# Encoder layer on eight cores: x tiles and weights on separate DMA queues, eight value groups ahead of the keys, last output tile in three parts

## What was changed

All x tiles are issued by SyncE: 0 to 2 at once, 3 once the first tile is scaled, 4 to 7 once the second half of vA has landed. GpSimd issues weights alone: vA in two halves at the start, kA and kvB behind the statistics of tile 5. LEAD becomes 8, three tiles are turned ahead of the first value group, and no value group stands between the first two key groups. Turning, scaling and squaring of later tiles get tables of their own. The broadcast gain is copied in two halves, and ScalarE makes a tiny square at the start. The last output tile is computed in parts of 512, 256 and 256 columns, each added and stored by itself.

```diff
-    LEAD = 5
-    FRONT = {e: e + LEAD for e in range(10)}
-    FRONT.update({11: 15, 13: 16, 15: 17, 17: 18, 19: 19})
+    LEAD = 8
+    V_AT = {e: e + 6 for e in range(2, 10)}
+    V_AT.update({11: 16, 13: 17, 15: 18, 17: 19})
+    XTURN_AT = {e: e + 7 for e in range(1, 10)}
+    XTURN_AT.update({11: 17, 13: 18, 15: 19})
+    XSCALE_AT = {e: e + 8 for e in range(9)}
+    XSCALE_AT.update({10: 17, 12: 18, 14: 19})
+    XSQ_AT = {0: (9,), 1: (10,), 2: (11,), 3: (12, 13)}
+    XSQ_AT.update({e: (e + 10,) for e in range(4, 10)})
+    LAST = [(6, 0, 512), (7, 512, 256), (4, 768, 256)]
...
 # TensorE
-            ins = PE.matmul(bank(half), lhsT=onesrow[:], rhs=grow[:, half * 512:(half + 1) * 512],
-                            start=True, stop=True)
-        ins.then_inc(s_gbc, 1)
-        x_turn(0)
+            PE.matmul(bank(half), lhsT=onesrow[:], rhs=grow[:, half * 512:(half + 1) * 512],
+                      start=True, stop=True).then_inc(s_gbc, 1)
+        for e in range(3):
+            x_turn(e)
         v_group(0)
-        x_turn(1)
-        for e in range(1, LEAD):
-            if e > 1:
+        x_turn(3)
+        v_group(1)
+        v_group(2)
+        for e in range(3, LEAD):
+            if e + 1 < LEAD:
                 x_turn(e + 1)
             v_group(e)
-            if e == 1:
-                x_turn(2)
         for e in range(NE):
-            if e in FRONT:
-                if FRONT[e] + 1 < NE:
-                    x_turn(FRONT[e] + 1)
-                v_group(FRONT[e])
+            if e in XTURN_AT:
+                x_turn(XTURN_AT[e])
+            if e in V_AT:
+                v_group(V_AT[e])
             if e >= 2:
                 turn(e - 2)
             k_group(e)
...
+                if tile == NT - 1:
+                    for piece, (bk, c0, w) in enumerate(LAST):
+                        if piece == 2:
+                            PE.wait_ge(s_fin, tile)
+                        for j in range(NFC):
+                            ins = PE.matmul(bank(bk)[:, 0:w], lhsT=uT[j][:, i * 128:(i + 1) * 128],
+                                            rhs=WD[j][:, c0:c0 + w], start=(j == 0), stop=(j == NFC - 1))
+                        ins.then_inc(s_dmm, 1)
+                    continue
...
 # VectorE
-        DVE.wait_ge(s_gbc, 1)
-        DVE.tensor_copy(out=gvec[:], in_=bank(0, 2)).then_inc(s_scale, 1)
+        for half in range(2):
+            DVE.wait_ge(s_gbc, half + 1)
+            ins = DVE.tensor_copy(out=gvec[:, half * 512:(half + 1) * 512], in_=bank(half))
+        ins.then_inc(s_scale, 1)
...
+                if tile == NT - 1:
+                    DVE.wait_ge(s_x2l[tile % 2], 16 * (tile // 2 + 1))
+                    for piece, (bk, c0, w) in enumerate(LAST):
+                        DVE.wait_ge(s_dmm, tile + 1 + piece)
+                        v = x2t[tile % 2][:, c0:c0 + w]
+                        DVE.tensor_tensor(out=v, in0=bank(bk)[:, 0:w], in1=v, op=ALU.add).then_inc(s_fin, 1)
+                    continue
...
 # ScalarE
+        ACT.wait_ge(s_scale, 1)
+        ACT.activation(out=early[:], in_=onesrow[0:1, 0:1], func=AF.Square)
         for e in range(4):
             x_square(e)
         for e in range(LEAD):
             v_copy(e)
-            x_square(e + 4)
+            if e < 4:
+                x_square(e + 4)
+            elif e == 6:
+                x_square(8)
...
 # GpSimd
-        load_x(0)
-        load_w("vA", 0, 2)
-        load_x(1)
-        load_w("vA", 1, 2)
         POOL.memset(identf[:], 0.0).then_inc(s_setp, 1)
...
         POOL.memset(mhalf[:], -0.5).then_inc(s_setp, 2)
-        for e in range(2, 4):
-            load_x(e)
+        load_w("vA", 0, 2)
+        load_w("vA", 1, 2)
...
-        x_rstd(0)
-        load_x(4)
-        load_x(5)
-        x_rstd(1)
+        for e in range(4):
+            x_rstd(e)
+        for e in range(2):
+            v_ones(e)
+        x_rstd(4)
+        x_rstd(5)
         load_w("kA")
-        load_x(6)
         load_w("kvB")
-        x_rstd(2)
-        x_rstd(3)
...
 # SyncE
         def x_load(e):
-            SP.wait_ge(s_hs, e - 4)
+            if e >= 8:
+                SP.wait_ge(s_hs, max(e - 7, 6))
             SP.dma_start(out=xt[e % 8][:], in_=xe[e * 128:(e + 1) * 128, :]).then_inc(s_xld[e % 8], 16)
...
         SP.dma_start(out=grow[:], in_=gmix).then_inc(s_gv, 16)
+        for e in range(3):
+            x_load(e)
         SP.dma_start(out=cst[:], in_=consts).then_inc(s_cst, 16)
-        x_load(7)
+        SP.wait_ge(s_hs, 1)
+        x_load(3)
+        SP.wait_ge(s_vA2, 16)
+        for e in range(4, 8):
+            x_load(e)
         for e in range(LEAD):
             v_store(e)
-            x_load(e + 8)
+            if e in (3, 4, 6, 7):
+                x_load({3: 8, 4: 9, 6: 10, 7: 11}[e])
         for e in range(NE):
-            if e in FRONT:
-                v_store(FRONT[e])
-                if FRONT[e] + 8 < NE:
-                    x_load(FRONT[e] + 8)
+            if e in V_AT:
+                v_store(V_AT[e])
+            if e + 12 < NE:
+                x_load(e + 12)
...
+        for piece, (_, c0, w) in enumerate(LAST):
+            SP.wait_ge(s_fin, NT + piece)
+            SP.dma_start(out=out[(NT - 1) * 128:, c0:c0 + w], in_=x2t[1][:, c0:c0 + w]).then_inc(s_ost[1], 16)
```

More of the change, by code:

```diff
@@ L130, in build_program @@
     qsB = at("qsB", [128, 1], F32, SM + 32)
+    early = at("early", [1, 1], F32, SM + 64)
     sinkexp = at("sinkexp", [128, 8], F32, SM + 96)
@@ L268, in build_program @@
     KAv = KAT[:].rearrange("p a (k b x c) -> p a k b x c", b=8, x=2, c=16)
-    NXP = 7
     VONES = (0, 1, 5, 6, 18, 19)
@@ L513, in branch @@
             if u == 0:
-                PE.wait_ge(s_xwy[c], 32 if c < NXP else 16)
+                PE.wait_ge(s_xwy[c], 16)
             if k < 2:
@@ L835, in dve_program @@
         DVE.tensor_copy(out=ident[:], in_=identf[:]).then_inc(s_ident, 1)
-        DVE.wait_ge(s_gbc, 1)
-        DVE.tensor_copy(out=gvec[:], in_=bank(0, 2)).then_inc(s_scale, 1)
+        for half in range(2):
+            DVE.wait_ge(s_gbc, half + 1)
+            ins = DVE.tensor_copy(out=gvec[:, half * 512:(half + 1) * 512], in_=bank(half))
+        ins.then_inc(s_scale, 1)
         h_scale(0)
-        for e in range(LEAD + 1):
+        for e in range(LEAD):
             h_copy(e)
-            h_scale(e + 1)
+            if e + 1 < LEAD:
+                h_scale(e + 1)
         for e in range(NE):
-            if e in FRONT:
[L844 to L847, removed]
+            if e in XSCALE_AT:
+                h_scale(XSCALE_AT[e])
+            if e in XTURN_AT:
+                h_copy(XTURN_AT[e])
             if e >= 1:
@@ L912, in x_square @@
         def x_square(e):
[L913 to L916, removed]
+            ACT.wait_ge(s_xld[e % 8], 16 * (e // 8 + 1))
             if e >= 4:
@@ L1043, in act_program @@
             v_copy(e)
-            x_square(e + 4)
+            if e < 4:
+                x_square(e + 4)
+            elif e == 6:
+                x_square(8)
         for e in range(NE):
-            if e in FRONT:
-                v_copy(FRONT[e])
+            if e in V_AT:
+                v_copy(V_AT[e])
             if e >= 2:
@@ L1050, in act_program @@
             square(e)
-            if e in FRONT and FRONT[e] + 4 < NE:
-                x_square(FRONT[e] + 4)
+            for x in XSQ_AT.get(e, ()):
+                x_square(x)
             root(e)
@@ L1115, in load_w @@
                            ).then_inc(s_vA2 if k == "vA" and part == 1 else s_w[k], 16)
-        def load_x(e):
-            POOL.dma_start(out=xt[e][:], in_=xe[e * 128:(e + 1) * 128, :]).then_inc(s_xwy[e], 16)
         def x_rstd(e):
@@ L1199, in pool_program @@
         POOL.wait_ge(s_setp, 4)
-        x_rstd(0)
-        load_x(4)
-        load_x(5)
-        x_rstd(1)
+        for e in range(4):
[4 more added lines that the diff above has]
+        x_rstd(5)
         load_w("kA")
-        load_x(6)
         load_w("kvB")
-        x_rstd(2)
-        x_rstd(3)
[L1209 to L1212, removed]
-        for e in range(NE):
[L1214 to L1218, removed]
+        x_rstd(6)
+        x_rstd(7)
+        for e in (5, 6):
+            v_ones(e)
+        x_rstd(8)
+        for e in range(NE):
+            for x in XSQ_AT.get(e, ()):
+                x_rstd(x)
+            if e in V_AT and V_AT[e] in VONES:
+                v_ones(V_AT[e])
             if 2 <= e < 10 and e % 2 == 0:
@@ L1400, in sp_program @@
         x2t_load(1)
-        for tile in range(NT):
+        for tile in range(NT - 1):
             SP.wait_ge(s_fin, tile + 1)
@@ L1405, in sp_program @@
                 x2t_load(tile + 2)
+        for piece, (_, c0, w) in enumerate(LAST):
+            SP.wait_ge(s_fin, NT + piece)
+            SP.dma_start(out=out[(NT - 1) * 128:, c0:c0 + w], in_=x2t[1][:, c0:c0 + w]).then_inc(s_ost[1], 16)
         SP.wait_ge(s_ost[0], 128)
-        SP.wait_ge(s_ost[1], 128)
```

(1 more changed line is left out.)

## The computation

```python
h  = rms_norm(x, norm_mix)                       # x: (2, 8192, 1024) float32
P  = h @ w_in        # -> q_A | k_A | v_A | q_B | k_B | v_B | gate_A | gate_B
A  = neighbourhood attention (8 heads of 64, window 8 x 16 on a grid 64 wide, q and k normalized)
Bm = sliding-window attention (8 query heads, 2 key heads, +-128 tokens, sink logit, q and k normalized)
y  = sigmoid(gate_A) * (A @ w_branch_a) + sigmoid(gate_B) * (Bm @ w_branch_b)
x  = x + y @ w_out
h  = rms_norm(x, norm_ffn)
x  = x + (silu(h @ w_gate) * (h @ w_up)) @ w_down      # hidden width 2816
```

## Where the time went without the edit

| | us |
|---|---|
| median of 3 runs | 951.64 (950.72 to 951.65) |
| the profiled execution | 949.14 |
| its span on the slowest core (core 3) | 948.1 |
| spans of the eight cores | 943.0 to 948.1 |
| TensorE busy | 921.7 |
| TensorE busy in the first 41.2 us | 23.6, granted clock 0.92 |
| TensorE busy from 50.0 to the end (898.1 us) | 889.3 |
| DMA share in the first 41.2 us | 0.95, 213 GB/s |

### Profiler output for the unedited kernel

How to read it: one execution, slowest core, us unless ns; L and a number is a source line. 1 busy time by engine, 2 the same in 40 slices (tenths; PEclk the granted TensorE clock), 3 DMA queues, 4 the chain that set the end, 5 groups by cost and what they waited for, 6 DMA issues and landing times.

```text
span 948.1 us, 16529 instructions; the slowest of 8 cores (943.0 to 948.1 us)
## 1 busy us (share of the span) xinstructions
PE 921.7 (97%) x5686; PEld 447.8 (47%) x5686; DVE 399.3 (42%) x622; ACT 332.3 (35%) x561; POOL 214.0 (23%) x290
## 2 busy tenths in 40 slices
PE   4799999999999999999999999999999999999998
PEld 2366654455554444444444444444444444444443
DVE  3466658676655656787734211122111111122211
ACT  3366556378887885122332210011101110011100
POOL 4233038833322423754412300000000000000000
PEclk9899999999999999999999999999999999999999
DMA  8977664388747863999786962200021000310012
GB/s 197 232 167 135 100 134 86 79 149 188 164 103 144 198 154 89 198 230 312 219 178 130 185 101 89 89 0 1 1 111 67 1 1 23 111 45 0 1 46 88
DMA packets 62978, 107.78 MB, mean 114 GB/s; under 512 B 21937, under 2 KB 37809, under 8 KB 62514
## 3 DMA queue, kind: packets, MB, share of 16 engines
q0 software_dynamic: 12384, 36.84, 24.3%
q1 hardware_dynamic: 50514, 69.89, 24.3%
HBM read 107.84 MB, written 27.83 MB: 143 GB/s over the span
## 4 chain that ended last, share of the span: by engine, by line
PE 90%; DMA 5%; issue 1%; DVE 1%; ACT 1%; POOL 1%; SPq 0%; DVEq 0%; ACTq 0%; POOLq 0%
PE ps L574 32%; PE ps L681 16%; PE ps L341 14%; PE ps L464 9%; PE ps L544 6%; DMA xt<-xe 3%; PE ps L520 3%; PE ps L528 3%; DMA gts<-sg 2%; PE ps L440 2%; PE ps L416 2%; PE ps L481 1%; PE ps L497 1%; PE ps L556 1%; PE ps L332 1%
## 5 line engine op out<-in xcount | busy, mean ns | idle before, releaser
L574 PE MATMUL ps<-hT,WGU 128*128 128x512 bf16 x1408 | 306.0, 379 | 0.0
L574 PEld LDWEIGHTS ps<-hT,WGU 128*128 128x128 bf16 x1408 | 137.6, 98 | 165.2
L1038 ACT ACTIVATE sgb<-ps 128x512 f32<-128x512 f32 x88 | 52.5, 597 | 359.9 <-PE ps L574 359.9
L831 DVE TENSOR_TENSOR uT<-ps,sgb 128x512 bf16<-128x512 f32 x88 | 60.9, 692 | 247.7 <-ACT sgb L1038 247.7
L681 PE MATMUL ps<-WD,uT 128*128 128x512 bf16 x704 | 152.6, 379 | 0.0
L464 PE MATMUL ps<-hT,wgr 128*128 128x512 bf16 x512 | 124.6, 380 | 1.6 <-ACT th L987 0.9
L681 PEld LDWEIGHTS ps<-WD,uT 128*128 128x128 bf16 x704 | 68.8, 98 | 83.1
L907 DVE TENSOR_TENSOR x2t<-ps,x2t 128x1024 f32<-128x1024 f32 x16 | 19.6, 1224 | 132.1 <-PE ps L681 132.1
L464 PEld LDWEIGHTS ps<-hT,wgr 128*128 128x128 bf16 x512 | 44.2, 98 | 56.6 <-issue 14.1
L1156 POOL TENSOR_SCALAR sg<-th 128x512 bf16<-128x512 f32 x64 | 41.7, 657 | 125.0 <-ACT th L987 65.5
L544 PE MATMUL ps<-Wout,yT 128*128 128x512 bf16 x256 | 60.3, 379 | 0.0
(11 more groups left out here) (107 smaller groups left out, 946.3 us busy)
## 6 DMA issues: line engine op xcount, KB each, us to landing
xt<-xe SPq DMA_DIRECT2D x29, 512.0 KB, 7.9
WGU<-w_gu POOLq DMA_DIRECT2D x22, 512.0 KB, 8.3
gts<-sg SPq DMA_DIRECT2D x64, 128.0 KB, 3.9
gl<-gts SPq DMA_DIRECT2D x32, 256.0 KB, 8.1
out<-xt SPq DMA_DIRECT2D x16, 512.0 KB, 8.2
x2t<-out SPq DMA_DIRECT2D x16, 512.0 KB, 3.3
out<-x2t SPq DMA_DIRECT2D x16, 512.0 KB, 2.6
WD<-w_dn POOLq DMA_DIRECT2D x22, 256.0 KB, 21.0
```

The costliest lines, as they stand in the source:

```text
L574: ins = PE.matmul(bank(2 * s + half), lhsT=WGU[j][:, half, c, :], rhs=hT[:, c, u * 512:(u + 1) * 512], start=(c == 0), stop=(c == 7))
L831: DVE.tensor_tensor(out=uT[j][:], in0=bank(2 * s + 1), in1=sgb[s][:], op=ALU.mult).then_inc(s_u, 1)
L1038: ACT.activation(out=sgb[s][:], in_=bank(2 * s), func=AF.Silu).then_inc(s_silu, 1)
```

## Forecast, written ahead of the run

It took the time to be fixed by what TensorE has multiplied when the gapless key stream starts, after waiting for data. The sum 9 - 0.8 + 1.4, about 9.6 us less, gave 942.0 us, range 938.5 to 947.0.

## Measured

Change in run time: +0.84%.

The changed kernel is slower: 958.53 us (957.61 to 960.22) against 951.18 us for the kernel before, measured beside it. The ratio is 1.0084, with a 95% interval of 1.0062 to 1.0107, so about 8 us more.

The account below looks back on a forecast made before the run.

Parts of the forecast that it names:

- A stream without a gap: TensorE, first key product to the end: almost no gap, so work multiplied before that stream starts fixes the time.
- Keys at 36 us: Start of the key products on TensorE: forecast at 36 us, against 41.07 before the change.
- 32 us of transfers: Loads before the first key product: 16.5 and 12.2 us, 29 us from about 3 us on, so 32 at best.
- kA to be issued at 23: Key weights: issued behind tile 5's statistics near 23, taking 12 to 13 us against 15.4 before, so keys at 36.
- eight value groups near 34: TensorE before the keys: vA complete at about 16 us, eight value groups with turns at 2.2 us each.
- "too early": DMA engines before the keys: busy 0.95 of the first 41 us, partly with tiles not needed yet.
- A stream 9 us ahead: TensorE when the keys begin: 41.1 + 3.9 - 36 = 9 us ahead, with 3.9 us of additional work done.
- Half clock: TensorE phases at half clock stay likely; 0.8 us is taken off the gain for them.
- The end, 1.4 us less: Add and store behind the last product: 1.23 and about 2.8 us become about 0.4 and 2.2 at a quarter width.
- The way to a slower kernel that the prediction named: Late kvB lands 28 us after issue, second key group waits until 53, TensorE at half clock: about 955 us; slower 0.05.

## Afterwards

### Why the prediction was wrong

**The main cause.** The kernel became 0.84% slower (951.18 to 958.53 us) by two losses of about 5 us each, less some 2 us gained at the end. The first loss is data that came too late, and it holds the largest single wait. The ninth x tile, tile 8, came after the first key group (a tile multiplied with the key weights) had been computed. TensorE stood still for 8.1 us on core 3 ahead of the turn (the transposition) of that tile, from 43 to 51 us, and then ran the next group at half clock, 3.62 us instead of 1.89. The tile had been issued at 31.1 us, although its buffer had been free since tile 0 was scaled, near 10 us; it travelled together with kA (issued 28.4) and kvB (29.0) and was squared at 47.2. With tiles 8 and 9 issued directly behind tile 7 this wait fell to at most 1.4 us on seven cores, and the kernel took 4.9 us less. With all transfers put back as they were it took 5.1 us less. The two agree within their uncertainty of 2.5 to 3 us, so the late x tiles can account for the part that the transfers cost. The second loss, about 5 us, remains with the transfers put back. It belongs to the new order of the work, and short waits for VectorE are what the traces show of it.

**A stream without a gap: the step that failed.** The prediction said that from the first key product on TensorE has almost no gap, and that the time is set by what is multiplied before. For the kernel before that holds: from 41.2 to 60 us TensorE was busy for 18.80 of 18.80 us. It was carried over to the changed kernel without asking whether the data for the second and third key groups would be there. There TensorE was busy for 10.66 of the same 18.80 us, at a granted clock of 0.73.

**Keys at 36 us: wrong.** They started at 41.04 on core 3, as late as before (41.07), with two value groups and one turn more done. The prediction had three figures for it.

- It added up 32 us of transfers, as if the DMA engines were busy all the time. They were busy for 0.81 of the first 41.2 us, where the old arrangement had 0.95, and moved 7.2 MB instead of 8.8. Tiles waited for the weights, kA for the statistics of tile 5, tile 8 for the scaling of tile 5 and the fourth value store.
- It took kA to be issued at 23 and to need 12 to 13 us; kA needed 12.5, but was issued at 28.4.
- It let TensorE end the eight value groups near 34, from 16 us on at 2.2 us each. They ran from 19.8 to 40.1 us, 2.5 us each, and TensorE then waited only 0.97 us for kA. So an earlier kA alone could not have brought the keys to 36. The first group had to wait for three turned tiles, the third of which was squared at 15.2 us, and the groups at 27.74, 30.58 and 33.43 us start 2.8 us apart, as the turns ahead of them wait up to 0.5 us for VectorE's scaling.

The sum asked only for the 6.3 MB that the first key group needs. The tiles beyond it, which the old kernel had called for "too early", are what keeps the second and third groups fed.

**A stream 9 us ahead: wrong.** The prediction had TensorE 9 us ahead when the keys begin and let it stay so. The account of core 3, in work that both kernels have to do: at the first key group the changed kernel was 3.9 us ahead. Up to the third it lost 10.5 us, 8.1 by standing still and 2.4 at half clock. From there to the queries it lost 4.4 us more, together 11.0 us behind (138.1 against 127.1). About 1.0 us came back in the attention stages and 1.8 us at the end, which gives the measured 8.2 us between the two spans.

**Half clock: too small.** The prediction took off 0.8 us for it, and it was 2.4 us. The granted clock on core 3 is recorded as 1.00 up to 41 us (although the first value group, at 19.80, took 3.08 us), 0.73 from 41 to 60 us, and 1.00 from 60 us on; the fall followed the standstill. The Trainium skill, TensorE: Matmul & The Clock Gate, Part 1, says of this clock: "the default state is throttled, and activity releases the throttle"; this trace agrees, in that the clock was low when work came back after 8.1 us of standstill and full again at 57 us, after TensorE had worked from 51 on.

**Put at nothing without a reason: the later order, 4.4 us.** The sum had no term for what the new order does behind the third key group. Three times the scaling of a late tile (17, 18, 19) stood on VectorE behind the reduction of the key group just multiplied, in steps that have no value group to cover it. Moving these three scalings one step forward took the three waits away (2.5 us by the records, 2.8 us at the start of the queries). The time fell by 2.2 us, which is within the uncertainty. Another 1.0 us is a wait for a normalized key just ahead of the queries, which stayed when the scalings were moved. The kernel before had no such waits, because its step with a turn also scaled the tile after it.

**The end, 1.4 us less: right.** With only the last tile split, the kernel before became 0.22% faster (interval 0.11 to 0.33%), 2.1 us. By the traces of core 3 the end is 1.7 to 1.8 us shorter, a little more than forecast.

**The way to a slower kernel that the prediction named: half right.** It had kvB land at 53 us, the second key group wait for it and TensorE fall to half clock, which gave about 955 us. kvB landed at 47.0 on core 3, at the same moment as tile 8, and the tile was first in TensorE's order. With the turn of tile 8 moved behind the second key group the wait became one of 3.2 us for kvB on the slowest core plus waits for tiles 8 and 9, and the time stayed at 1.0067 of before. With tiles 8 and 9 early no core waited for kvB, which landed at 43.6 on core 3. The mechanism of the loss, late data and TensorE at half clock, was thus named, but with the wrong transfer and at a chance of one in twenty.

**Are the waits between transfers the fault?** Not by themselves. Without any of them, and with kA and kvB issued early, the kernel stayed at 1.0070 of before: on core 3 tile 3 was squared at 27.3 us instead of 19.2, the keys started at 49.6, and the idle time only lay earlier. The tiles went on one queue and the weights on the other, and both advanced together: kA landed at 26.6 us, just ahead of tile 3, although its first product came only at 49.6. The Trainium skill, DMA: Bandwidth & Descriptors, Queues, rings and completion order, states that each DMA engine goes round between its queues packet by packet; the two queues of this trace that progress side by side agree with it. With x tiles 0 to 6 and the weights on one queue in the order of their use, the share was 0.93 to 0.95, no wait from the first key group to 60 us was over 1.1 us, and the time was 1.0030 of before.

**What stays open.** The kernel with all its transfers put back was still 0.30% slower than before, although its last tile is worth 0.22%: if the two add up, the order costs about 0.5%, 5 us. There the first key groups started 3.9 us later than before as a mean of eight cores, as much as the 3.9 us of additional work ahead of them, so that nothing was won; the queries then started 6.1 us later. Late scalings explain 2.2 to 2.8 us of that, and the wait for the normalized key 1.0. The rest is seen on core 7 as 2.1 us lost between the first and the third key group, in short waits for the scaling and the copy of tiles 8 and 9. The wait for the normalized key and these short waits were not tested by themselves, nor were the small changes at the start, nor both repairs in one kernel.

### What to carry to other kernels

When work is moved ahead of a stream that had no gap, add up the data for the stage that follows as well, not only for the first product of it, and check the DMA share: 1.6 MB that were not moved in the first 41 us were missing a few microseconds later. The share alone does not tell enough: at 0.85 to 0.87 nothing was won where what moved was not what was needed next. Of the arrangements tried here the best put tiles and weights on one queue in the order of their use; the one that sent both off at once on two queues lost as much as the changed kernel, within the uncertainty. Count the stores as well, which share a queue with the loads. When a helper step is rescheduled, look at what stands before it in its engine's order in the shortest step of the loop.

### What the runs showed of the hardware

- A single x tile of 512 KB landed in 3.6 us on core 6 when it was issued at 59.3 us, after a stretch with a DMA share of 0.34. The median on core 3 is 8.2 us, and tile 8, with kA and kvB in flight, took 16 us.
- Two transfers on GpSimd's queue landed one behind the other: kvB, half the size of kA and issued 0.6 us behind it, landed 6.1 us after it (47.0 against 40.9 on core 3).
- Value stores of 130 KB issued by SyncE behind two more x tiles kept their buffers so long that ScalarE waited for them, up to 10.0 us on one core in two waits. In the changed kernel, where these tiles come behind the fourth and fifth store, there was no such wait.
- One wait moved was not one wait saved. Three different repairs of the same 8 us gap (tile early, turn late, no waits) gave 4.9, 1.6 and 1.3 us, the last two within their uncertainty of nothing.
